# The last expert pair of a mixture-of-experts layer: two residual tiles placed in PSUM between the up couples

## The diff under test

The products that place tiles 0 and 1 move from behind the first two down couples to behind the second and third up couple of the last pair, behind a wait until VectorE has read all gate banks. So that the placed tiles can stay in banks 0 to 3, the transposes of `hid` in the last pair go to banks 4 to 7, and ScalarE copies from there. As the first down product writes banks 4 and 5, it waits for the first two of those copies, where it waited for one.

```diff
--- before.py
+++ after.py
@@ -1274,21 +1274,24 @@
                 pe.wait_ge(sem("sum_ready"), 8 * i + 8)
                 for kk in range(4):
                     widen(i, 1, kk, first)
+                    if last and kk in (1, 2):
+                        pe.wait_ge(sem("silu_ready"), 4 * i + 4)
+                        x2_placed(kk - 1)
                 pe.wait_ge(sem("silu_ready"), 4 * i + 4)
                 if not last:
                     gather(i + 1, 0, KC, 4)
                 for n in range(4):
                     pe.wait_ge(sem("hid_ready"), 4 * i + n + 1)
-                    hb = bank((0, 1, 6, 7)[n])
+                    hb = bank((4, 5, 6, 7)[n] if last else (0, 1, 6, 7)[n])
                     for f in range(4):
                         ins = nc.tensor.transpose(hb[:, f * P:(f + 1) * P],
                                                   hid[:, n * 512:(n + 1) * 512]
                                                   .rearrange("q (p b) -> q b p", b=4)[:, f, :], ident)
                     ins.then_inc(sem("hidT_mm"), 1)
                 for kk in range(2):
+                    if last and kk == 0:
+                        pe.wait_ge(sem("hidT_ready"), 4 * i + 2)
                     narrow(i, kk, first)
-                    if last:
-                        x2_placed(kk)
                 if last:
                     half_narrow(i, 2, 0)
                     pe.wait_ge(sem("hidT_ready"), 4 * i + 4)
@@ -1587,7 +1590,7 @@
                     xe_out(i + 1, 4)
                 for n in range(4):
                     act.wait_ge(sem("hidT_mm"), 4 * i + n + 1)
-                    fn(hidT[:, n * 512:(n + 1) * 512], bank((0, 1, 6, 7)[n]), ACT.Copy) \
+                    fn(hidT[:, n * 512:(n + 1) * 512], bank((4, 5, 6, 7)[n] if last else (0, 1, 6, 7)[n]), ACT.Copy) \
                         .then_inc(sem("hidT_ready"), 1)
                 act.wait_ge(sem("put_T"), i + 1)
                 fn(put, bank(7), ACT.Copy).then_inc(sem("put_ready"), 1)
```

## The computation

```python
def expert_choice_moe(h, router_w, w_gate, w_up, w_down):
    cap = CAPACITY * S // N_EXPERTS          # 2 * 512 / 16 = 64
    ...
    gates, idx = lax.top_k(jnp.swapaxes(aff, 1, 2), cap)
    xe = h[bidx, idx]
    hid = silu(einsum('becd,edf->becf', xe, w_gate)) * einsum('becd,edf->becf', xe, w_up)
    ye = einsum('becf,efd->becd', hid, w_down) * gates[..., None]
    return jnp.zeros_like(h).at[bidx, idx].add(ye)

def reference(...):
    ...
    x = x + gt2 * moe                        # x: 512 x 1024
    return rmsnorm(x, final_g)               # D = 1024, FF = 2048
```

## The kernel as it stood

| | us |
|---|---|
| median of 3 runs | 1530.73 (1529.8 to 1531.04) |
| the profiled execution's own time | 1528.51 |
| its span in the trace | 1526.7 |
| TensorE busy | 1387.0 (91%) |
| VectorE busy | 449.8 (29%) |
| ScalarE busy | 218.8 (14%) |
| chain that ended last: PE / DMA | 65% / 27% |

### One profiled run, no edit

How to read it: one execution, slowest core, us unless ns; L and a number is a source line. 1 busy time by engine, 2 the same in 40 slices (tenths; PEclk the granted TensorE clock), 3 DMA queues, 4 the chain that set the end, 5 groups by cost and what they waited for, 6 DMA issues and landing times.

```text
span 1526.7 us, 21676 instructions
## 1 busy us (share of the span) xinstructions
PE 1387.0 (91%) x9315; PEld 650.9 (43%) x9315; DVE 449.8 (29%) x813; ACT 218.8 (14%) x444; POOL 39.1 (3%) x45
## 2 busy tenths in 40 slices
PE   4999999999899995999999799799799889889888
PEld 1444544445677553353353253253253243243332
DVE  2799554852247315112102102102102101101102
ACT  2035003332322011110010010010010010010002
POOL 2001230000000000000000000000000000000000
PEclk9999999999999996999999999999999999999999
DMA  9953142263206547999999999999999999999996
GB/s 348 361 200 111 56 111 83 84 185 97 96 4 222 202 200 298 371 393 430 427 428 428 428 427 429 428 428 430 427 429 428 428 430 427 429 429 428 429 425 253
DMA packets 94487, 483.49 MB, mean 317 GB/s; under 512 B 36347, under 2 KB 53837, under 8 KB 64213
## 3 DMA queue, kind: packets, MB, share of 16 engines
q1 hardware_dynamic: 94365, 482.49, 78.1%
q10 hardware_dynamic: 56, 0.01, 0.0%
HBM read 470.93 MB, written 10.50 MB: 315 GB/s over the span
## 4 chain that ended last, share of the span: by engine, by line
PE 65%; DMA 27%; DVE 2%; issue 2%; SPq 1%; ACT 1%; POOL 1%; DVEq 0%; PEldq 0%; POOLq 0%
PE psum L1213 15%; DMA arena<-in_exp_w_up_dram 14%; DMA arena<-in_exp_w_gate_dram 11%; PE psum L1230 11%; PE psum L619 10%; PE psum L707 7%; PE psum L1174 4%; PE psum L1106 3%; PE psum L1022 2%; DMA arena<-in_ada_w_dram 2%; PE psum L1321 1%; SPq L283 1%; PE psum L1250 1%; PE psum L754 1%; PE psum L786 1%
## 5 line engine op out<-in xcount | busy, mean ns | idle before, releaser
L1213 PE MATMUL psum<-arena 128*64 128x512 f32 x2048 | 469.0, 615 | 76.7 <-DMA arena<-in_exp_w_up_dram 58.6
L1213 PEld LDWEIGHTS psum<-arena 128*64 128x64 f32 x2048 | 161.5, 141 | 376.6 <-issue 361.7
L1230 PE MATMUL psum<-arena 128*64 128x512 f32 x960 | 209.0, 593 | 7.2 <-issue 5.4
L619 PE MATMUL psum<-arena 128*128 128x512 f32 x336 | 147.5, 599 | 1.4 <-DVE arena L1674 1.4
L1230 PEld LDWEIGHTS psum<-arena 128*64 128x64 f32 x960 | 80.8, 137 | 129.7 <-issue 129.5
L707 PE MATMUL psum<-arena 128*128 128x512 f32 x256 | 122.0, 610 | 0.0
L619 PEld LDWEIGHTS psum<-arena 128*128 128x128 f32 x336 | 63.8, 192 | 82.3 <-issue 79.7
L2056 DVE TENSOR_TENSOR arena<-arena,psum 128x512 f32<-128x512 f32 x32 | 19.8, 681 | 261.1 <-PE psum L1213 261.1
L2073 DVE TENSOR_TENSOR arena<-psum,arena 128x1024 f32<-128x1024 f32 x7 | 8.6, 1224 | 250.3 <-PE psum L1230 250.3
L2048 DVE TENSOR_TENSOR arena<-arena,psum 128x512 f32<-128x512 f32 x32 | 19.8, 681 | 177.2 <-ACT arena L1585 177.2
L1576 ACT ACTIVATE arena<-psum,arena 128x128 f32<-128x128 f32 x64 | 24.4, 457 | 328.2 <-PE psum L1174 328.2
(11 more groups left out here) (282 smaller groups left out, 1108.2 us busy)
## 6 DMA issues: line engine op xcount, KB each, us to landing
arena<-in_exp_w_gate_dram SPq DMA_DIRECT2D x64, 2048.0 KB, 23.8
arena<-in_exp_w_up_dram SPq DMA_DIRECT2D x58, 2048.0 KB, 26.6
arena<-in_exp_w_down_dram SPq DMA_DIRECT2D x54, 2048.0 KB, 27.0
arena<-in_ada_w_dram SPq DMA_DIRECT2D x24, 1024.0 KB, 9.8
arena<-in_exp_w_down_dram SPq DMA_DIRECT2D x18, 1024.0 KB, 12.6
arena<-in_w_in_dram SPq DMA_DIRECT2D x16, 1024.0 KB, 5.8
arena<-in_exp_w_up_dram SPq DMA_DIRECT2D x12, 1024.0 KB, 7.8
arena<-in_x_dram SPq DMA_DIRECT2D x2, 2048.0 KB, 8.5
```

Of the source, the lines that this page charges most:

```text
L619: ins = mm(bank(b % 4), by(w_ring[g % 2], KC)[:, k, j * P:(j + 1) * P], by(hT, KC)[:, k, :], start=(k == 0), stop=(k == KC - 1))
L1213: ins = mm(bank(4 * kind + n)[e * 64:(e + 1) * 64, :], by(xeT, KC)[:, k, e * 64:(e + 1) * 64], row_half(j + e, r, first)[:, n * 512:(n + 1 ...
L1230: ins = mm(bank(4 + n)[e * 64:(e + 1) * 64, :], by(hidT, FBLK)[:, 4 * kk + b, e * 64:(e + 1) * 64], by(ring[(j + e) % RING], 4)[:, b, n * ...
```

## Forecast, written ahead of the run

The expert weight stream was taken to bound the last pair, with TensorE gapless past 1486.80 setting the end. 1530.7 us less 1.9 for the second placement, nothing for the first, gave 1528.8 us, range 1527.5 to 1530.4.

## Measured

The edit hardly moved the run time (-0.21%).

| | before | after |
|---|---|---|
| median | 1530.03 us (1527.71 to 1536.27, 15 runs) | 1526.94 us (1522.96 to 1529.77, 15 runs) |
| profiled execution | 1528.51 us | 1527.01 us |
| its span | 1526.7 us | 1525.0 us |

The ratio is 0.9979 with a 95% interval of 0.9970 to 0.9988: the changed kernel is faster by 1.8 to 4.6 us, 3.2 us at the middle. The median before, over 15 runs, is 0.7 us lower than over the first three.

The account below looks back on a forecast made before the run.

Parts of the forecast that it names:

- the path: Last pair: the expert weight stream bounds the kernel until its end, TensorE trailing; past 1486.80 TensorE runs gapless.
- the two terms of the sum: 1530.7 us for the kernel before, less 1.9 us for the placement that leaves the gapless stretch.
- Tile 0 returns nothing: Ahead of the second down couple at 1486.80: the first placement's 0.20 and 1.98 us only become idle time.
- the added wait: First down couple's wait for the second copy, met near 1477.15, ahead of the transposes' end: costs at most 0.1 us.
- The margin: Last transfer lands near 1506.6, last down products want its data near 1507.0: some 0.4 us to spare.
- The size of the gain: The second placement leaves the gapless stretch and returns 1.91 us, if no later transfer becomes the limit.
- The starting value: Time of the kernel before, from which the sum subtracts: 1530.7 us.
- The chance of 0.08 for a faster kernel: A gain over 0.2% would need both placements to count, 1526.9 us; the arrival at 1486.80 stands against it.
- The risk that was named: Longer idle before the second down couple lowers TensorE's clock; two or three products slowed 1.7 us each, 1532 to 1534 us.

## Looking back

### Why the prediction missed: the path was read rightly, the two terms of the sum and the range were not

The prediction was 1528.8 us, within 1527.5 to 1530.4: 1530.7 us before, less 1.9 us for one of the two placements. Measured were 1526.94 us, against 1530.03 before.

**The main cause of the gain.** TensorE runs without a gap from the second down couple of the last pair to the scatter, and the placement of tile 1 stood in that stretch. Moved behind the third up couple it costs nothing, as TensorE waits 2.7 us there for weights. In the traces the stretch from the start of the last up couple to the end shows it with little disturbance:

| kernel | last up couple starts, us | span, us | from there to the end, us |
|---|---|---|---|
| before | 1467.25 | 1526.7 | 59.45 |
| before, run again | 1471.31 | 1530.7 | 59.39 |
| banks changed, no placement moved | 1467.01 | 1526.4 | 59.39 |
| before, with extra products put into two waits | 1464.07 | 1523.5 | 59.43 |
| tile 0 alone moved | 1468.89 | 1530.0 | 61.11 |
| tile 1 alone moved | 1467.98 | 1525.3 | 57.32 |
| after | 1467.65 | 1525.0 | 57.35 |
| after, run again | 1468.55 | 1525.9 | 57.35 |

The three traces with tile 1 moved are at 57.3 us, four of the other five at 59.4: the change is worth 2.1 us at the end of the kernel. With tile 1 alone moved the kernel took 1526.52 us against 1530.05, all that the full change gives.

**Tile 0 returns nothing.** The prediction held that the second down couple waits for its weights, so that what stands ahead of it is free. This step held. The weights land at 1486.7 us before the change and the couple starts at 1486.80, after 0.20 us of idle time. After it they land at 1487.1 and the couple starts at 1487.18, after 2.09 us. In all eight traces, whether tile 0 was moved or not, the couple starts 19.5 us behind the last up couple. With tile 0 alone moved the ratio of the times was 0.9996 (0.9983 to 1.0009), which agrees but would allow a gain of up to 2.6 us.

**The banks and the added wait cost nothing.** This held too, as far as the traces show: with the banks alone changed the stretch to the end is 59.39 us against 59.45.

**The transfers do not become the limit.** The margin was put at 0.4 us and was half of it. After the change the last weights land at 1507.0, about 0.2 us ahead of the products that read them, and TensorE shows no gap there.

**The size of the gain** was put at 1.9 us, the time of the four placement products in the chain of waits. At the end of the traces it is 2.1 us. From the start of the second down couple to that of the next half couple were 8.93 us with the placement between them and 6.89 without it, so 2.04: followed by the placement the down couple takes 7.02 us to the next start, and followed by more down products 6.89. The medians differ by more, by 3.1 us (1.8 to 4.6).

**The starting value was too high.** The sum subtracted from 1530.73 us, the median of three runs. Over the 15 runs beside those of the changed kernel the median was 1530.03, and over 35 further runs 1530.05. From there, less 2.1, the sum gives 1527.9 us, which is still 1.0 us above the 1526.94 measured. So of the miss of 1.9 us, 0.7 is the starting value, 0.2 the size of the placement, and 1.0 is not explained by the traces.

**The rest of 1.0 us stays open.** In the two comparisons that have the kernels before and after side by side, 50 runs before have a mean of 1530.00 us and 27 after one of 1526.91: 3.1 us between the means, with 0.9 us for twice the standard error, worked out from the spreads of the two sets (2.02 and 1.78 us). The 2.1 us of the traces lie just outside. Three explanations are left. It can be chance: the interval of the ratio in the first comparison reaches down to 1.8 us, and in the second to 1.4. It can be something with the banks: with the banks alone changed the ratio was 0.9990 (0.9979 to 1.0001), though its trace shows nothing. And it can be the clock. The last up couple of the kernel before comes behind a wait of 2.7 us with nothing behind it to absorb a slow product; with tile 1 moved that wait is 0.8 us. In the second to seventh pair the fourth up couple ran slow, 8.4 to 8.8 us in place of 7.09, in 16 of 48 cases; all 16 are among the 26 in which it came behind a wait of 2.7 to 3.0 us. At a rate of 16 in 48, some 1.5 us each would make 0.5 us on the mean (an estimate). But in none of the three traces in which the last up couple stood behind 2.7 us was it slow, and filling the waits alone, with nothing moved, gave a ratio of 1.0004 (0.9989 to 1.0018), which neither shows nor excludes it.

**The range failed with it.** It left 1.3 us below the forecast. The 35 runs of the kernel before in one comparison spread over 1524.84 to 1533.9 us, where the first three had spread over 1529.8 to 1531.04, and the cause sits far from the change: between two traces with the same code there, the first gate product starts at 598.22 in one and at 604.54 us in the other, 6.3 of the 7.2 us by which their last up couples differ. The chance of 0.08 for a faster kernel went with the view that a gain over 0.2% (3.06 us) needs both placements to count. Only one counts, and the measured gain of 0.21% (0.12 to 0.30%) leaves it undecided on which side of 0.2% it lies.

**The risk that was named is real, but smaller than feared.** The prediction gave as its way to the slower side that the idle time ahead of the second down couple lets TensorE's clock fall and slows two or three products. With tile 0 alone moved one trace shows this for one couple: granted clock 0.81 over the couple, 8.78 us in place of 7.09, and 61.11 us to the end in place of 59.4. In the two traces of the full change the same idle time of 2.1 us was followed by 7.09 us. Over the eight traces, 95 of 192 expert couples that came behind a wait of 1.6 us or more ran over 7.3 us, and none of the 133 behind a shorter recorded wait. The Trainium skill, "TensorE: Matmul & The Clock Gate", Part 1, says that "the default state is throttled, and activity releases the throttle"; by that rule, waits on weights can lower the clock, and these counts agree.

### What to carry to other kernels

At the end of a kernel ask of each piece of work which wait stands behind it. A piece ahead of a transfer that is still to land is free already; a piece behind the last such wait is worth its full time. Here it was worth moving only the second of two alike. Read a change of 0.1% from the stretch behind the last common point of the two traces rather than from total times. Take the starting value of a forecast, and the width of its range, from the spread of many runs, and compare only times that were taken side by side: the kernel before has a mean of 1529.84 us over 35 runs on one chip and of 1528.94 over 23 on another. A move that only turns hidden work into idle time ahead of exposed products brings nothing and can cost the clock, as in the one trace with tile 0 alone moved.

### What the runs showed of the hardware

- An idle time of 2.09 us on TensorE can be followed by a couple at a granted clock of 0.81, 8.78 us in place of 7.09; in the eight traces this slowing came behind half of the 192 waits of 1.6 us or more, and behind none of the 133 shorter ones.
- A product of another shape between two groups of the down products takes more than its own time: 2.04 us from start to start for four products that the chain puts at 1.91.
- One kernel, executed twice, can differ by several us at the same instruction: the last up couple of the kernel before starts at 1467.25 and at 1471.31 us, and from there to the end both take 59.4 us.
